# Gated attention outputs transposed by the DMA engines instead of TensorE, in an encoder layer on 8 cores

## The diff under test

The item `turn` is no longer done by TensorE (eight transposes into a PSUM bank) and VectorE (a copy to oT). ScalarE issues one DMA transpose for each tile, from oab to oT. TensorE's first P of a block, and GpSimd before it writes the next tile into oab, wait for the landing. `turn` no longer takes one of the PSUM banks in turn. The normalised tokens (T) are transposed on TensorE as before.

```diff
 def weight(item):
-    return {"P": 0.5, "T": 0.35, "turn": 0.35}.get(item[0], 1.0)
+    return {"P": 0.5, "T": 0.35, "turn": 0.0}.get(item[0], 1.0)
...
-FILLS = ("T", "KA", "KB", "VB", "VA", "QA", "QB", "Z", "G", "P", "Y", "turn", "A", "AT", "AG")
+FILLS = ("T", "KA", "KB", "VB", "VA", "QA", "QB", "Z", "G", "P", "Y", "A", "AT", "AG")
...
+    d_oT = [sem("d_oT%d" % t) for t in range(4)]
...
     def pe_prog(e):
-        def turn(item):
-            _, k, t = item
-            e.wait_ge(s_oab, 4 * (4 * k + t) + 4)
-            bank = bank_of(item)[:, :].bitcast(BF16)
-            for j in range(8):
-                m = e.transpose(out=bank[:, j * 128:(j + 1) * 128],
-                                in_=oab[:, j // 4, (j % 4) * 128:(j % 4 + 1) * 128], identity=idb[:])
-            m.then_inc(s_fill, 1)
...
             elif what == "P":
                 _, _, fc, pi = item
                 if fc == 0 and pi == 0:
-                    e.wait_ge(s_oT, 4 * (k + 1))
+                    for t in range(4):
+                        e.wait_ge(d_oT[t], 16 * (k + 1))
...
     def act_prog(e):
+            elif what == "turn":
+                t = item[2]
+                if t == 0 and k >= 2:
+                    e.wait_ge(s_fill, C.fill["P", k - 2, 7, 1] + 1)
+                    e.wait_ge(s_ssy, 8 * (k - 1))
+                if t == 0 and k < 2:
+                    e.wait_ge(s_texp, 24 + 7)
+                    e.wait_ge(s_fill, C.fill["AG", 3] + 1 if k else 1)
+                e.wait_ge(s_oab, 4 * (4 * k + t) + 4)
+                e.dma_start_transpose(out=oT[:, k % 2, :, t * 128:(t + 1) * 128],
+                                      in_=oab[:].rearrange("p a b -> p (a b)")).then_inc(d_oT[t], 16)
...
     def dve_prog(e):
-            elif what == "turn":
-                t = item[2]
-                bank = filled(item)[:, :].bitcast(BF16)
-                e.tensor_copy(out=oT[:, k % 2, :, t * 128:(t + 1) * 128],
-                              in_=bank.rearrange("p (a b) -> p a b", b=128)).then_inc(s_oT, 1)
...
     def pool_prog(e):
             elif what == "fin":
                 if 4 * k + t >= 1:
-                    e.wait_ge(s_oT, 4 * k + t)
+                    e.wait_ge(d_oT[(t - 1) % 4], 16 * ((4 * k + t - 1) // 4 + 1))
```

More of the change, by code:

```diff
@@ L341, in build @@
     s_th, s_sz, s_m, s_mT = sem("th"), sem("sz"), sem("m"), sem("mT")
-    s_esadd, s_rd, s_otmp, s_oab, s_oT = (sem(n) for n in ("esadd", "rd", "otmp", "oab", "oT"))
+    s_esadd, s_rd, s_otmp, s_oab = (sem(n) for n in ("esadd", "rd", "otmp", "oab"))
+    d_oT = [sem("d_oT%d" % t) for t in range(4)]
     s_ssy, s_sy, s_ry, s_t1, s_xo = (sem(n) for n in ("ssy", "sy", "ry", "t1", "xo"))
@@ L408, in emptied @@
             return s_sz, 8 * k + 4 * item[2] + item[3] + 1
-        if what == "turn":
-            return s_oT, 4 * k + item[2] + 1
         if what == "G":
@@ L574, in pe_prog @@
                 rows(item, mT, unit_of_work(item), 0, 512)
-            elif what == "turn":
-                turn(item)
             elif what == "qk":
```

## What the kernel has to compute

```python
h = rms_norm(x, g_pre) * (1 + scale) + shift
proj = jnp.einsum('bsd,de->bse', h, w_in)
qa, ka, va, za, qb, kb, vb, zb, ga, gb = jnp.split(proj, cuts, axis=-1)
oa = neighbourhood_attention(qa, ka, va, na_rpb)      # 8 heads of 64
oa = oa.reshape(B, S, NA_WIDTH) * jax.nn.silu(za)     # width 512
ob = sliding_window_attention(qb, kb, vb, sink)       # 8 heads of 64
ob = ob.reshape(B, S, SW_WIDTH) * jax.nn.silu(zb)     # width 512
merged = (jax.nn.sigmoid(ga) * jnp.einsum('bse,ed->bsd', oa, w_pa)
          + jax.nn.sigmoid(gb) * jnp.einsum('bse,ed->bsd', ob, w_pb))
y = jnp.einsum('bsd,de->bse', merged, w_out)
return x + gate * rms_norm(y, g_post)
```

## Where the time went without the edit

| | before |
|---|---|
| time, median of 3 runs | 2763.96 us (2759.39 to 2842.42) |
| the profiled execution's time | 2755.62 us |
| its span on the slowest core (core 3) | 2754.1 us |
| spans of the 8 cores | 2730.4 to 2754.1 us |
| busy: TensorE, VectorE, ScalarE, GpSimd | 95%, 52%, 51%, 25% |
| moved by the DMA engines | 470.79 MB, 171 GB/s |

### Its profile

The page is one execution under the profiler, slowest core; times in us unless marked ns, Lnnn a source line. Parts: engine busy times, 40 slices in busy tenths (PEclk is TensorE's granted clock), DMA queues, the critical chain, the costliest instruction groups (busy, mean ns, idle before and its releaser), DMA issues.

```text
span 2754.1 us, 60365 instructions; the slowest of 8 cores (2730.4 to 2754.1 us)
## 1 busy us (share of the span) xinstructions
PE 2617.9 (95%) x20400; PEld 1277.6 (46%) x20400; DVE 1438.3 (52%) x2499; ACT 1408.8 (51%) x2094; POOL 676.0 (25%) x992
## 2 busy tenths in 40 slices
PE   6789799999999999999999999999999899999977
PEld 3444344444444454445444444444444444444433
DVE  1355355565645555555555565555555555556553
ACT  3455355554555545455555545554555455555532
POOL 1012222231322222222223232222222222313222
PEclk9999899999999999999999999999999999999989
DMA  9665954554555454445454544555454545444444
GB/s 276 166 181 142 217 190 158 188 167 157 182 163 196 154 187 158 159 158 185 165 180 170 175 167 161 182 161 190 154 180 156 164 161 181 159 172 152 156 138 134
DMA packets 91349, 470.79 MB, mean 171 GB/s; under 512 B 10776, under 2 KB 10904, under 8 KB 68016
## 3 DMA queue, kind: packets, MB, share of 16 engines
q1 hardware_dynamic: 53472, 323.79, 35.0%
q0 software_dynamic: 25488, 99.10, 12.9%
q10 hardware_dynamic: 12096, 44.05, 4.9%
HBM read 424.92 MB, written 57.18 MB: 175 GB/s over the span
## 4 chain that ended last, share of the span: by engine, by line
PE 82%; DMA 9%; issue 3%; DVE 2%; POOL 1%; ACT 1%; SPq 0%; DVEq 0%; POOLq 0%; ACTq 0%
PE MM L443 34%; PE MM L435 21%; PE MM L568 10%; DMA y<-xr 5%; PE OB L518 5%; PE S L493 4%; DMA wbuf<-wu 2%; PE S L498 2%; PE MM L452 2%; PE MM L473 1%; PE MM L554 1%; DVE xr L826 1%; PE MM L464 1%; DMA hT<-w_ada 1%; ACT PT L665 1%
## 5 line engine op out<-in xcount | busy, mean ns | idle before, releaser
L443 PE MATMUL MM<-hT,wbuf 128*128 128x512 bf16 (+1 forms) x4720 | 1117.0, 381 | 19.1 <-DMA wbuf<-wu 14.3
L665 ACT ACTIVATE PT<-S 128x1024 bf16<-128x1024 f32 x650 | 664.2, 1022 | 291.1 <-PE S L498 148.8
L443 PEld LDWEIGHTS MM<-hT,wbuf 128*128 128x128 bf16 x4720 | 424.5, 98 | 490.4 <-issue 55.0
L648 ACT ACTIVATE th<-MM 128x512 f32<-128x512 f32 x480 | 286.2, 596 | 503.4 <-PE MM L443 372.9
L706 DVE TENSOR_TENSOR PT<-PT,TN 128x1024 bf16<-128x1024 bf16 x350 | 280.1, 801 | 397.0 <-ACT PT L665 394.7
L435 PE MATMUL MM<-wbuf,hT 128*128 128x512 bf16 x1952 | 462.8, 381 | 5.6 <-DMA wbuf<-wu 4.1
L933 POOL TENSOR_TENSOR mT<-m 128x512 bf16<-128x512 f32 x160 | 213.2, 1332 | 567.1 <-DVE m L807 566.0
L929 POOL TENSOR_TENSOR oab<-otmp,sz 128x256 bf16<-128x256 f32 x320 | 220.0, 708 | 442.1 <-DVE otmp L733 441.6
L706 DVE TENSOR_TENSOR PT<-PT,TS 128x1024 bf16<-128x1024 bf16 x230 | 183.7, 799 | 255.8 <-ACT PT L665 255.5
L568 PE MATMUL MM<-oT,wbuf 128*128 128x512 bf16 x1280 | 315.3, 380 | 0.0
L435 PE MATMUL MM<-wbuf,mT 128*128 128x512 bf16 x1280 | 306.0, 383 | 9.8 <-POOL mT L933 5.8
(11 more groups left out here) (81 smaller groups left out, 1941.7 us busy)
## 6 DMA issues: line engine op xcount, KB each, us to landing
wbuf<-win_bf SPq DMA_DIRECT2D x152, 1024.0 KB, 5.5
wbuf<-win_bf SPq DMA_DIRECT2D x152, 768.0 KB, 5.0
xs<-xe ACTq DMA_DIRECT2D x84, 512.0 KB, 4.7
xr<-xe POOLq DMA_DIRECT2D x80, 512.0 KB, 5.4
y<-xr POOLq DMA_DIRECT2D x80, 512.0 KB, 6.1
wbuf<-win_bf SPq DMA_DIRECT2D x19, 512.0 KB, 6.9
wbuf<-wu POOLq DMA_DIRECT2D x8, 1024.0 KB, 13.6
win_bf<-wbuf SPq DMA_DIRECT2D x8, 1024.0 KB, 10.1
```

Of the source, the lines that this page charges most:

```text
L443: m = e.matmul(bank[:, 0:ntok], lhsT=ws[:, kc, c0:c0 + 128], rhs=src[:, kc, 0:ntok], start=(kc == 0), stop=(kc == 7))
L648: e.activation(out=th[:, i % 2, :], in_=bank[:, :], func=AF.Tanh, scale=0.5).then_inc(s_th, 1)
L665: e.activation(out=PT[:, n % NPT, :], in_=S[:, :], func=AF.Exp).then_inc(s_exp, 1)
```

## Timing with the edit

Faster: a run takes 0.5% less time than it did.

The changed kernel takes 2745.25 us (median of 5 runs, 2736.0 to 2749.36); the kernel before takes 2763.96 us. The ratio of the two is 0.995, with an interval from 0.9925 to 0.9974: about 14 us faster, clear of the noise and far from 2%.

A forecast was written before the change was run, and what follows sets the result against it. TensorE was taken to bound the kernel, busy for 95% of the span. From 2764 us, minus 36 for transposes leaving its queue, plus 24 for landing waits, gave 2752 us, range 2714 to 2850 us.

The forecast's parts named there:

- TensorE's queue time, 36 us (80 times 0.45): On TensorE's path: 640 transposes of the gated output leave, 80 tiles by 0.45 us, saving 36 us.
- VectorE's copies are worth little: VectorE's copy out of PSUM goes too, but VectorE has 2% of the chain, so little is gained.
- If the transpose lands in about 8 us, TensorE waits for 1 to 1.5 us per block, 20 to 30 us in all.: At each block's first output projection, TensorE was expected to wait for the last tile's DMA transpose to land.
- 7 us of room: Between a block's last-tile transposes, at 1304.09, and the first matmul reading them, at 1311.07; 20 times.
- The term of 24 us: TensorE's landing waits at block starts, forecast as 20 to 30 us in all, added as 24 us in the sum.
- the waits for GpSimd's gating, 13.7 us in all: TensorE's waits ahead of the transposes, 13.7 us, would go, but most would return as DMA waits at the end.
- ScalarE's issue: ScalarE issues 80 DMA transposes in program order, each behind a gating wait; may delay an exponential here and there.
- The slow side: Slow transposes share rings with weight loads; TensorE stands 5.5 us at 20 block starts, 110 us; slower by over 2%: 0.38.

## Review

### Why the prediction came out near, and which step of it missed

The prediction was 2752 us, within 2% and a little faster; measured were 2745.25 us, ratio 0.995. The main cause of the outcome: TensorE sets the time, and 80 tiles' transposes left its queue at 0.50 us each in the steady blocks, those from the third to the eighteenth (16 blocks fell from 2048.8 to 2016.5 us on the median core). Most of that was lost again in three places, blocks 1 and 18 of 0 to 19 and the end, which is block 19, and in a wider spread between the cores: with the DMA transposes left out the kernel took 0.984 of the time before, about 45 us less, with them 0.995 and in a repetition 0.9965, about 14 and 10 us less. Times of stretches below are medians of the 8 cores.

- **TensorE's queue time, 36 us (80 times 0.45).** The mechanism is right, the size low. The steady blocks fell by 32.3 us for 64 tiles, 0.50 us a tile; 0.45 is the matmuls' time and the rest is smaller waits. With TensorE's transposes put back beside the DMA's, the same stretch took 2051.9 us and the kernel 37 us more than the changed one. Without TensorE's transposes and without the DMA's, the median core took 47.7 us less than before, about 12 us more than the 36 of the sum, for waits went too: on core 3, TensorE's waits in the steady blocks fell from 27.0 us before to 18.8 us in the changed kernel.
- **VectorE's copies are worth little.** Right: with them out but TensorE's transposes in, the steady stretch was no shorter than before (2051.9 against 2048.8 us).
- **"If the transpose lands in about 8 us, TensorE waits for 1 to 1.5 us per block, 20 to 30 us in all."** This is the step that missed. The transposes landed after 4.5 us in the median, those of a block's last tile, the ones with 7 us of room, after 3.6 us in the steady blocks. There TensorE waited for a landing once on all 8 cores together, for 0.9 us; the kernel without any transfer had the same steady blocks (2014.9 against 2016.5 us). The term of 24 us came out near the true loss by chance: without transposes, block 1, block 18 and the end were 7.6, 6.8 and 7.6 us shorter, 22 us in all, and 20 us on the median core over the whole run, the one at the end for a last landing and the other two from causes that the prediction didn't have.
- **What those causes are.** In block 1 and block 18 one transpose each meets output stores, residual loads and weight loads (in block 1's case also the first cast and store of the weights), and the transfers beside it stand for several us. In block 18 on core 3 the DMA engines moved 91 GB/s for 5 us with packets in flight all the time, weights came after 15.4 us instead of 5.7, and TensorE waited for 8.4 us. In block 1 output stores came after 10.1 and 9.4 us instead of 3.4 and 5.6, and TensorE waited for 6.4 us behind GpSimd, which waited for the stores, and VectorE, which waited for GpSimd. With just those two transposes and the last one back on TensorE, the three stretches were 124.4, 126.2 and 68.4 us, against 131.9, 131.6 and 72.1 with all transposes by DMA, and the kernel took 0.9907 of the time before. With a plain copy of the same bytes in the same pieces block 1 and block 18 were 124.3 us each, so in these two it is the transposing.
- **The end.** The prediction said that the waits for GpSimd's gating, 13.7 us in all, would mostly come back at the last tile. They did: TensorE's longest was 10.4 us before and 11.0 us after (core 3), and the stretch grew from 68.5 to 72.1 us, for the landing took 4.4 us and the eight matmuls and VectorE's copy 0.45 and 0.68 us. The plain copy had 72.0 us there.
- **ScalarE's issue.** It costs 1.25 us of its queue each, against 0.34 us for a plain load, but ScalarE is busy for half of the time and the steady blocks show no price of it.
- **The slow side, 2838 us for a landing after 12 to 13 us.** It didn't come; of 80 landings on a core one to three took over 12 us (first profile), and none of these was of a block's last tile, which TensorE waits for.
- **What the prediction didn't reckon with: the metric is the slowest of eight cores.** In the profiled executions the slowest core stood 16 us above the median core, before 8 us. Over all executions that the ratios compare it was 21 us in the median, before 10 us, and 9 us without transposes. The median core gained 28 us, the time of the kernel about 14, and 10 in the repetition. The held transfers can't be the whole reason, for with the plain copy, which held next to none, the distance was still 16 us: there four cores waited for 12.6 to 16.7 us at the first output projection.

The Trainium skill, page "VectorE: DVE Perf Modes", section "The three transpose paths", gives 1309 ns for a 128x128 transpose by DMA and 390 ns by TensorE. Taken eight times, the first would be an estimate of 10.5 us by that page; this case's trace has 4.4 us from issue to landing for eight such blocks. On TensorE it has 0.22 us for one and 0.45 us for all eight, which overlap. The measured values decide here.

The Trainium skill, page "DMA: Bandwidth & Descriptors", section "Rules for kernel authors", says that a transpose next to ordinary DMAs needs nothing. It says so beside a warning of corrupted data. In time these runs show a price: 104 packets of over 3.5 us with transposes, 1 with plain copies, and block 1 and block 18 longer by 7.6 and 7.3 us than with plain copies.

It stays open by what mechanism the transposes hold the transfers beside them, and which partner it takes: in steady blocks too they overlap with stores and loads, and mostly nothing stands still. Open too is what share of the wider spread between the cores each kind of late landing has. Not tried was moving the transposes or the stores apart in time.

### What to carry to other kernels

When one engine sets the time, what leaves its queue is won at its price there, here 0.45 to 0.5 us a tile, if the substitute lands within the room that the order of work gives it; compare the landing with the room at each place, not in the mean. Look out for a DMA transpose that falls into a dense stretch of other transfers; the few that do are cheap to leave on TensorE: with three of 80 left there the three places took 7.5, 5.4 and 3.7 us less, and the ratio was 0.991 instead of 0.995 and 0.9965 (at the edge of the noise). On several cores, look at the spread of the spans as well as at their median, for a rare stall on one core is paid by all.

### What the runs showed of the hardware

- With DMA transposes some packets stood for 3.5 to 10.7 us: 104 and 141 such packets on 8 cores in the two profiled executions of the changed kernel, 97 and 106 of them on other queues than that of the transposes, 3 before, 2 without transposes and 1 with a plain copy of the same 256 KB in the same 256-byte pieces.
- In a dense stretch a plain copy within the core's memory lands late as well (block 1's tile 1 after 12.9 to 17.9 us on the 8 cores, the DMA transpose after 15.5 to 21.8 us), but the first two output stores, beside it, landed after 3.6 to 8.3 us, against 7.8 to 12.7 us on five of eight cores with the transpose.
- A DMA transpose of 128x1024 bf16 within the core's memory took ScalarE's queue 1.25 us to issue and landed after 3.0 us at best and 4.4 us in the median (core 3); the plain copy took 0.61 us to issue and landed after 2.9 and 4.4 us.
- After 8.4 us without work, TensorE's granted clock was 0.50, and eight matmuls of 512 columns took 3.57 instead of 1.89 us, so a wait costs more than its length.
